# A plain product moved ahead of the last up unit, and the left parts moved one slot forward

### What does this kernel compute?

```python
def swiglu(h, w_gate, w_up, w_down):
    return (jax.nn.silu(h @ w_gate) * (h @ w_up)) @ w_down

for layer in range(DEPTH):
    ...
    h = rms_norm(x, norm_ffn_pre[layer])
    f = swiglu(h, ffn_w_gate[layer], ffn_w_up[layer], ffn_w_down[layer])
    x = x + rms_norm(f.astype(x.dtype), norm_ffn_post[layer])
```

### Which lines change?

The first block's P1 (plain, gate tile 0 on the first activations) goes ahead of the last up unit on every engine: it takes that unit's number, and the unit takes the next. The high and low parts of S1 to S4 move together to the slot of the last up unit but one, ahead of the form and parts of P5, which move to the slot of the last up unit.

```diff
--- before.py
+++ after.py
@@ -110,6 +110,8 @@
         self.layer, self.j, self.index, self.first = layer, j, index, j == 0
         self.base, self.e, self.m = u, e, m
         self.u = {name: u + i for i, name in enumerate(ENTRIES)}
+        if self.first:
+            self.u["P1"] = u - 1
         self.up, self.gate, self.down = n, n + 1, n + 2
         self.head_up, self.next = n_head + 1, None
         self.form = {name: len(FORMS) * index + i + 1 for i, name in enumerate(FORMS)}
@@ -296,18 +298,22 @@
     def left(name):
         return Task("sums", 2 * body.layer + 1, body.layer, what=name)
 
-    tasks = []
+    def ahead_of(slot, before, lead):
+        return range(ahead(before, lead), min(ahead(slot.u, lead), body.u["P5"]))
+
+    tasks, before = [], slots[0].u - 1
     for i, s in enumerate(slots):
-        last = len(slots) - 1 - i
+        if i == len(slots) - 1:
+            tasks.append(Task("first_product", src=body))
         tasks += half(s, 0)
-        tasks += [hi(u) for u in range(ahead(s.u - 1, HI_LEAD), min(ahead(s.u, HI_LEAD), body.base + 1))]
-        tasks += [lo(u) for u in range(ahead(s.u - 1, LO_LEAD), min(ahead(s.u, LO_LEAD), body.base + 1))]
-        if last == 1:
-            tasks += [Task("form", src=body, what="P5"), hi(body.base + 1), lo(body.base + 1)]
-        if last == 0:
-            tasks += [left("S1"), left("S3")]
+        tasks += [hi(u) for u in ahead_of(s, before, HI_LEAD)] + [lo(u) for u in ahead_of(s, before, LO_LEAD)]
+        before = s.u
+        if i == len(slots) - 2:
+            tasks += [left("S1"), left("S3"), left("S2"), left("S4")]
+        if i == len(slots) - 1:
+            tasks += [Task("form", src=body, what="P5"), hi(body.u["P5"]), lo(body.u["P5"])]
         tasks += half(s, 1) + s.post
-    return tasks + [left("S2"), left("S4")]
+    return tasks
 
 
 def boundary_tasks(b):
@@ -457,6 +463,7 @@
         n_gate, n_up = plan.n, plan.n + 1
         head = [plan.slot(w, kg, n, kg == 0, kg == NC - 1, layer=layer)
                 for w, n in (("gate", n_gate), ("up", n_up)) for kg in range(NC)]
+        head[-1].u += 1
         for b, part in ((2 * layer, slots), (2 * layer + 1, head)):
             for slot in part:
                 slot.b = b
@@ -1256,6 +1263,12 @@
                             mm.then_inc(half_done, 1)
                 mm.then_inc(unit_done, 1)
 
+            def rows(kg, t):
+                return [b[:, kg * KT:(kg + 1) * KT, t * P:(t + 1) * P] for b in (h_hi, h_lo)]
+
+            def first_product(body):
+                single(body.u["P1"], product1, *rows(0, 0), True, True)
+
             def transposes(e, pieces):
 
                 if e >= 2:
@@ -1303,6 +1316,8 @@
                         transposes(task.e, [(input_tile(task.e, k), src[:, task.t, k * P:(k + 1) * P]) for k in range(KT)])
                     else:
                         transposes(task.e, quarter(task.e, src, task.t))
+                elif task.kind == "first_product":
+                    first_product(task.src)
                 elif task.kind == "tile_unit":
                     tile_unit(task.slot)
                 elif task.kind == "par" and task.i == 0:
@@ -1386,9 +1401,6 @@
                     pe.wait_ge(*ready)
                     transposes(e + t, quarter(e + t, tok, t))
 
-                def rows(kg, t):
-                    return [b[:, kg * KT:(kg + 1) * KT, t * P:(t + 1) * P] for b in (h_hi, h_lo)]
-
                 def open_bank(body, name, column, t):
 
                     if name == first_of(column, t):
@@ -1415,6 +1427,7 @@
                         rows_of = (left_hi[left], left_lo[left])
                     single(body.u[name], bank, *rows_of, start, stop)
 
+
                 def down(body, j):
 
                     for t in range(NT):
@@ -1436,7 +1449,7 @@
                         if name == "P1":
                             if not body.first:
                                 pe.wait_ge(copied[0], body.index)
-                            formed(body, name, product1, rows(0, 0), True, True)
+                                first_product(body)
                         elif name == "P5":
                             if not body.first:
                                 pe.wait_ge(copied[1], body.index)
```

### What does the profiler show before the change?

How to read it: one execution, slowest core, us unless ns; L and a number is a source line. 1 busy time by engine, 2 the same in 40 slices (tenths; PEclk the granted TensorE clock), 3 DMA queues, 4 the chain that set the end, 5 groups by cost and what they waited for, 6 DMA issues and landing times.

```text
span 2232.6 us, 26301 instructions
## 1 busy us (share of the span) xinstructions
PE 2202.4 (99%) x10011; PEld 1812.0 (81%) x10011; DVE 1688.6 (76%) x1680; ACT 1176.9 (53%) x1330; POOL 309.9 (14%) x253
## 2 busy tenths in 40 slices
PE   8999999999999999999999999999999999999998
PEld 6888888788888888888787888787788888888886
DVE  5587467788888888888746555777888888888886
ACT  6677545545554444454655555546454444444543
POOL 0851001200000000000121001003000000000001
PEclk9999999999999999999999999999999999999999
DMA  8545444466564445664564545455565445565543
GB/s 306 184 162 172 167 132 151 170 226 226 189 225 174 172 171 205 222 226 152 177 214 137 170 151 169 170 169 191 196 219 186 173 171 204 208 226 204 211 170 113
DMA packets 213883, 416.52 MB, mean 187 GB/s; under 512 B 12328, under 2 KB 14976, under 8 KB 213248
## 3 DMA queue, kind: packets, MB, share of 16 engines
q1 hardware_dynamic: 213040, 414.29, 53.0%
q10 hardware_dynamic: 720, 0.56, 0.1%
HBM read 412.73 MB, written 2.10 MB: 186 GB/s over the span
## 4 chain that ended last, share of the span: by engine, by line
PE 92%; DVE 3%; DMA 2%; issue 1%; ACT 1%; SPq 1%; ACTq 0%; POOLq 0%; POOL 0%; DVEq 0%
PE acc L1241 69%; PE acc L1254 12%; PE tp L1264 2%; PE sc L1254 2%; PE pv L1254 2%; DMA raw<-in_ffn_w_gate 1%; PE sc L1344 1%; DVE w_lo L1499 1%; PE pv L1373 1%; PE sc L1340 1%; DMA raw<-in_ev_w_in 1%; PE pv L1368 1%; ACT w_hi L909 0%; DMA yacc<-in_x_T 0%; PE sc L1323 0%
## 5 line engine op out<-in xcount | busy, mean ns | idle before, releaser
L909 ACT ACTIVATE w_hi<-raw 128x2048 fp32r<-128x2048 f32 x321 | 612.9, 1915 | 454.8 <-DVE raw L1512 93.4
L1499 DVE TENSOR_TENSOR w_lo<-raw,w_hi 128x2048 fp32r<-128x2048 f32 x321 | 735.8, 2303 | 134.8 <-ACT w_hi L909 92.3
L1241 PE MATMUL acc<-w_hi,h_hi 128*128 128x512 f32 x1576 | 431.5, 396 | 4.4 <-ACT h_hi L955 2.7
L1241 PE MATMUL acc<-w_hi,h_lo 128*128 128x512 f32 x1576 | 423.3, 390 | 1.6 <-DVE h_lo L1537 1.4
L1241 PE MATMUL acc<-w_lo,h_hi 128*128 128x512 f32 x1576 | 422.6, 390 | 1.1 <-DVE w_lo L1499 1.1
L1241 PEld LDWEIGHTS acc<-w_hi,h_lo 128*128 128x128 f32 x1576 | 295.9, 188 | 64.9 <-DVE h_lo L1537 2.7
L1241 PEld LDWEIGHTS acc<-w_lo,h_hi 128*128 128x128 f32 x1576 | 296.0, 188 | 64.1 <-DVE w_lo L1499 1.6
L1241 PEld LDWEIGHTS acc<-w_hi,h_hi 128*128 128x128 f32 x1576 | 291.1, 188 | 64.6 <-issue 6.7
L1241 PE MATMUL acc<-w_hi,y_hi 128*128 128x512 f32 x832 | 224.5, 392 | 0.7 <-ACT y_hi L1113 0.7
L1241 PE MATMUL acc<-w_lo,y_hi 128*128 128x512 f32 x832 | 222.6, 389 | 0.0
L1241 PE MATMUL acc<-w_hi,y_lo 128*128 128x512 f32 x832 | 222.5, 389 | 0.0
(11 more groups left out here) (250 smaller groups left out, 2315.6 us busy)
## 6 DMA issues: line engine op xcount, KB each, us to landing
raw<-in_ffn_w_gate SPq DMA_DIRECT2D x56, 1024.0 KB, 5.3
raw<-in_ffn_w_up SPq DMA_DIRECT2D x56, 1024.0 KB, 6.7
raw<-in_ffn_w_down SPq DMA_DIRECT2D x56, 1024.0 KB, 10.3
raw<-in_od_w_in SPq DMA_DIRECT2D x48, 1024.0 KB, 5.1
raw<-in_ev_w_in SPq DMA_DIRECT2D x37, 1024.0 KB, 5.2
raw<-in_ev_w_out SPq DMA_DIRECT2D x16, 1024.0 KB, 5.1
gx<-in_ffn_w_up SPq DMA_DIRECT2D x16, 1024.0 KB, 7.0
queries<-in_ffn_w_up SPq DMA_DIRECT2D x16, 1024.0 KB, 7.2
```

Of the source, the lines that this page charges most:

```text
L909: act.activation(w_hi[u % HI][:, :, :], raw[place.buf][:, :, :], ACT.Copy).then_inc(hi_done, 1)
L1241: mm = pe.matmul(acc[n % 2][t][:, :], operand(lhs, a, k, t), w[:, k, :], start=first and k == 0 and j == 0, stop=last and k == KT - 1 and ...
L1499: dve.tensor_tensor(w_lo[u % LO][:, :, :], raw[plan.place[u].buf][:, :, :], w_hi[u % HI][:, :, :].bitcast(F32), ALU.subtract).then_inc(lo_ ...
```

### How long did it take before?

| what | value |
| --- | --- |
| time, median of 3 runs | 2231.12 us (2230.73 to 2232.74) |
| the profiled execution: its own time, its span | 2234.35 us, 2232.6 us |
| TensorE (PE) busy | 2202.4 us, 99% |
| VectorE (DVE) busy | 1688.6 us, 76% |
| ScalarE (ACT) busy | 1176.9 us, 53% |
| GpSimd (POOL) busy | 309.9 us, 14% |
| mean granted TensorE clock | 0.997 of full |

### What was expected?

TensorE was taken to bound the kernel, waiting at the handover on a chain from gate tile 0's load through VectorE. 2231.1 + 4.4 - 1.0 + 0.3 = 2234.8 us, range 2231.2 to 2238.2 us.

### Did it help?

About level: a run takes 0.13% more time than it did.

The changed kernel took 2235.48 us (median of 20 runs, 2234.09 to 2237.10), the kernel before 2231.90 us in 20 runs on the same chip: a ratio of 1.0013, 95% interval 1.0007 to 1.0019. The medians are 3.6 us apart; by the ratio it is 2.9 us, with an interval of 1.6 to 4.2 us. That is small but outside the noise.

A forecast was written before the change was run, and what follows sets the result against it.

The forecast's parts named there:

- The main cause: At the handover to the first block, the last up unit's low part joins gate tile 0's chain: +4.4 us in all.
- The waits changed their names: Handover waits of 2.56 and 1.16 us for left parts become waits for gate tile 0, P5's form and its parts.
- The earlier landing of gate tile 0: At the handover, gate tile 0 lands sooner as gate tile 1's load waits: 0.5 us a layer, -1 us.
- The clock term: TensorE's low clock at the second layer's handover may vanish or also come in the first layer: counted as +0.3 us.
- The way to the other side: Gate tile 0 lands 2.2 us sooner each layer, cancelling the added low part, and the low clock stays away: 2229.7 us.

### Why was the prediction right, and where it was off?

The forecast was 2234.8 us, slower by 0.17%, in a range of 2231.2 to 2238.2 us; the measured time is 2235.48 us, slower by 0.13% (interval 0.07 to 0.19%). The side and the main term held, one small term did not, and one is open.

**The main cause held.** The step was that the last up unit's low part, made early before, enters the chain of work that begins with the landing of gate tile 0, at +2.2 us in each layer. (It was not made in the 9.52 us for which VectorE stood idle, as the prediction has it, but ahead of them, at 411.34 us; and the chain has one gap, 1.98 us for the high part of P5's weights, before and after alike. Neither changes the sum.) The chain, from the start of gate tile 0's high part to the release of the low pass of P3, the product after P5, was 18.90 us before and 21.09 us after, in both layers: +2.19 us twice, 4.4 us in all. With P1 still ahead on TensorE but the up unit's parts made first again, the chain was 18.89 and 18.90 us and the kernel took 2232.80 us, beside 2232.35 us for the kernel before. With P1 ahead alone, the left parts where they had been, the kernel took 2236.70 us and the chain 21.10 and 21.11 us; with the left parts moved alone it took 2231.69 us, with a chain of 18.89 and 18.90 us. One low part of 2.2 us a layer, in the wrong place in VectorE's order, is the cost of the change.

**The waits changed their names, as forecast.** The 2.56 and 1.16 us of P5 for the left parts are gone. In their place P1 waits 1.53 and 1.13 us for gate tile 0 in the first layer and 1.13 us in the second, where P5 also waits 1.31 and 1.06 us for its weights (in the first layer TensorE, at its low clock, came to P5 too late to wait), and P3's wait fell from 2.7 to 1.8 us only because TensorE came to it later. P1's waits cost nothing: with 1.11 and 1.13 us of them left in and the chain put right, P3's low pass was released as early as in the kernel before, within 0.1 us over both layers.

**The earlier landing of gate tile 0 did not come.** The step said that gate tile 0 would land 0.5 us sooner a layer, -1.0 us, since the load of gate tile 1 is issued later and no longer shares the queues. That load did move (it was issued at 424.28 us, after gate tile 0 had been used), but gate tile 0's high part started 5.17 and 3.56 us after the start of the last up unit but one, against 4.95 and 3.55 us before. The term measured +0.2 us, not -1.0, and 0.2 us is no more than this start differs between traces of kernels with the same loads (4.75 to 4.95 us in the first layer). In these runs the tile waited for the loads issued ahead of it, not for the one behind: issuing gate tile 0 ahead of two up tiles started its high part 6.04 and 5.53 us sooner. The Trainium skill, in DMA: Bandwidth & Descriptors, section Queues, rings and completion order, says that each DMA engine takes the descriptors of a ring in ring order; both traces agree, 0.2 us for the load behind and 5.5 to 6.0 us for the loads ahead.

**The clock term is open.** The prediction counted +0.3 us for a fall of TensorE's clock that might go away in the second layer or also come in the first. In the profiled execution of the kernel before the low clock fell on the work behind P3's release, where nothing hides it: 6.03 us from there to the next dense unit, against 4.71 us in the first layer. In that of the kernel after it fell on P1 and the last up unit, 0.50 and 0.71 of full clock for 8 us, and the release came 21.09 us after gate tile 0 all the same, since VectorE's chain hid it. The two differ by 1.3 us, but two executions don't show what it is on average. 4.4 + 0.2 = 4.6 us of later release stand against a difference of the medians of 3.6 us, and 2.9 us by the ratio, with an interval of 1.6 to 4.2 us. In the profiled pair the low clock fills that gap: from the start of the first layer's last up unit but one to the end the two are 3.4 us apart, and 4.7 us without its 1.3 us. Whether it does so on average was not shown.

**That the numbers agree so well is in part luck.** The forecast was +3.7 us and the medians are 3.6 us apart, but the sum has -1.0 us for an earlier landing that did not come. Without it the forecast would have been +4.7 us, which is what the releases show and more than the interval of the measured time. The wrong term stood in for something that kept the measured difference smaller, perhaps the clock.

**The way to the other side did not open.** It needed gate tile 0 to land 2.2 us sooner by itself. Where the loads were reordered so that its high part started 5.5 to 6.0 us sooner, the changed kernel took 2229.05 us. But the kernel before with the same loads took 2225.22 us, so even then the change was the slower of the two.

### What carries over to other kernels?

When a product is moved ahead on one engine, look at what its number does to the order on the others: an engine that takes its work in order loses time when the piece that waits for a late load is put in front of one that could already run. A wait that vanishes is worth something only if the release behind it moves too; here P5's wait went away and P3's release came 2.4 and 2.2 us later. Where the chain begins with a landing, first move its load ahead of the loads that are needed later: that one line of load order was worth 0.31% on the kernel before (interval 0.19 to 0.43%), more than the order of the products.

### What was not expected of the hardware?

VectorE and GpSimd slow each other down. In the kernel before with gate tile 0 loaded early, a low part that takes 2.29 us alone took 3.29 us beside GpSimd's left sums; in the changed kernel with the same loads a sum that takes 1.29 us took 3.22 us beside the low parts. The kernel before shows it too: 3.22 us for the sum beside the last up unit's low part, against 1.29 us in the changed kernel, where that low part had moved away. The timeline of the changed kernel with the early load shows the same in the second layer, where a left low part of otherwise 0.68 us took 1.77 us:

```profile
1542.00 6.04 DVE L1512 TENSOR_TENSOR w_lo<-raw,w_hi 128x2048 fp32r<-128x2048 f32 x2 [7.16 <-ACT w_hi L916]
1547.96 1.77 DVE L1541 TENSOR_TENSOR y_lo<-prob,y_hi 128x512 fp32r<-128x512 f32 x1
```

The Trainium skill, in GPSIMD Engine Reference, section 1. Specifications, says that the two share their interfaces to SBUF and contend when VectorE's instruction reads two SBUF inputs, as these do; the trace agrees, with 2.29 going to 3.29 us.

The low clock of TensorE comes and goes at this handover from one execution to the next: of the seven kernels profiled, each with two handovers, five handovers had it behind P3's release, where the way from there to the next dense unit took 6.0 to 6.3 us instead of 4.7. Two more had it ahead of the release, where it cost nothing that shows.
